# Stick-breaking heads between the projection blocks, and two weight splits per layer boundary on POOL

### Which function is being tuned?

```python
def stick_breaking_mixer(xn, w_qkv, w_o):
    b, s, _ = xn.shape
    qkv = (xn @ w_qkv).reshape(b, s, 3, SB_HEADS, SB_HEAD_DIM)
    q, k, v = [qkv[:, :, i].transpose(0, 2, 1, 3).astype(jnp.float32) for i in range(3)]
    ...
        z = jnp.einsum('bhqd,bhkd->bhqk', qb, k) * scale
        mask = key_pos[None, :] < q_pos[:, None]
        log_beta = jax.nn.log_sigmoid(z)
        log_1m_beta = jnp.where(mask, jax.nn.log_sigmoid(-z), 0.0)
        suffix = lax.cumsum(log_1m_beta, axis=3, reverse=True) - log_1m_beta
        weights = jnp.where(mask, jnp.exp(log_beta + suffix), 0.0)
        return jnp.einsum('bhqk,bhkd->bhqd', weights, v)

def second_block(x, ...):
    h = x
    for i in range(DEPTH_2):
        xn = rms_norm_2(h, norm_gains[i, 0])
        ...
        h = h + rms_norm_2(m, norm_gains[i, 1])
        f = squared_relu_mlp(rms_norm_2(h, norm_gains[i, 2]), ffn_w_up[i], ffn_w_down[i])
        h = h + rms_norm_2(f, norm_gains[i, 3])
    return h
```

### What does the change do?

The 19 steps of a head each become, for a pair of heads, a "logits", a "suffix" and a "mixv" (value products) step, and these stand between the query and key blocks and the two halves of the second value block. The logits bank moves from the four work banks to the four accumulator banks (ACC), the value products from ACC to work banks. Weights of the heads have eight places in place of four. In "post", POOL makes the low halves of the second and third of the next four weight tiles, between its two inverse roots. It concerns seven of the eight posts.

```diff
@@ -166,14 +166,25 @@
     for layer in range(4):
         add("norm", 2 + 2 * layer, 4 if layer == 1 else 2)
         if layer in (0, 3):
-            add("nblk", ("sv", 0), 4, 4, layer // 3)
+            which = layer // 3
+            add("nblk", ("sv", 0), 4, 4, which)
             add("scales", layer, 1)
-            for d in ("sq", "sk"):
-                for c in range(4):
-                    add("tblk", (d, c), 1, 2, layer // 3)
-            add("nblk", ("sv", 1), 2, 4, layer // 3)
-            for h in range(SBH + 3):
-                add("sb", h, h < SBH, 0, layer // 3)
+            add("tblk", ("sq", 0), 1, 2, which)
+            add("tblk", ("sk", 0), 1, 2, which)
+            add("logits", 0, 0, 0, which)
+            for c in range(1, 7):
+                add("tblk", (("sk", "sq")[c % 2], (c + 1) // 2), 1, 2, which)
+                add("suffix", c - 1, 0, 0, which)
+                if 0 <= c - 2 < 4:
+                    add("mixv", c - 2, 1, 0, which)
+                add("logits", c, 0, 0, which)
+            add("nhalf", ("sv", 0), 2, 2, which)
+            add("suffix", 6, 0, 0, which)
+            add("logits", 7, 0, 0, which)
+            add("nhalf", ("sv", 1), 0, 2, which)
+            add("suffix", 7, 0, 0, which)
+            for c in range(4, 8):
+                add("mixv", c, 1, 0, which)
         elif layer == 1:
             for d in ("cc", "cu", "cb"):
                 for c in range(4):
...
@@ -483,7 +502,11 @@
         HID = area(0, NT, 512)
 
         QT, KT, VT = area(0, KC, S), area(2048, KC, S), area(4096, NT, D)
-        AB, LN, SPB, WX = (area(6144 + 1536 * i, 4, 384) for i in range(4))
+        AB, LN, SPB, WX0 = (area(6144 + 1536 * i, 4, 384) for i in range(4))
+        WX1 = XS[:].rearrange("p a b -> p (a b)")[:, 0:1536].rearrange("p (a b) -> p a b", a=4)
+
+        def weights_of(h):
+            return (WX0, WX1)[h // 4 % 2][:, h % 4, :]
 
         CB, HP, CV = area(0, KC, S), area(2048, KC, 258), area(4112, KC, S)
 
...
@@ -624,12 +647,12 @@
                 tile_wait(act, k - SPL, it, per)
             act.copy(whi[:, k % SPL, :], raw[:, k % RAW, :]).then_inc(hi_made, 1)
 
-        def make_lo(k, it=None, per=None):
-
-            dve = nc.vector
+        def make_lo(k, it=None, per=None, eng=None):
+
+            eng = nc.vector if eng is None else eng
             n = 0 if it is None else it * per["tiles"]
-            dve.wait_ge(hi_made, n + (k + 1))
-            dve.tensor_tensor(wlo[:, k % SPL, :], raw[:, k % RAW, :],
+            eng.wait_ge(hi_made, n + (k + 1))
+            eng.tensor_tensor(wlo[:, k % SPL, :], raw[:, k % RAW, :],
                               whi[:, k % SPL, :].bitcast(F32), ALU.subtract).then_inc(lo_made, 1)
 
         FFN_PER = {"tiles": 8, "used": 7, "unit": 1}
...
@@ -686,6 +709,12 @@
                 n = roots.get(s.name, 0)
                 if s.name == "norm":
                     n = {0: 2, 2: 1, 6: 1, 8: 1}.get(s.arg, 0)
+                if s.name == "post" and s.arg != ("ffn", 3):
+                    inv_sqrt(1)
+                    pool.wait_ge(lo_made, s.k + 1)
+                    for k in (s.k + 1, s.k + 2):
+                        make_lo(k, eng=pool)
+                    n -= 1
                 for _ in range(n):
                     inv_sqrt({"dtok": 16, "dnorm": 8, "norm": 1 if s.arg == 0 else NT}.get(s.name, 1))
                 if s.name == "norm":
...
@@ -1003,29 +1031,26 @@
                     split.upto(s.k + 4)
                     for t in range(NT):
                         h_wait()
-                elif s.name == "sb":
-                    h = a
-                    if h < SBH:
-                        if h == 0:
-                            act.preload_act_table_set("natural_log_exp_and_others")
-                        b = h % 4
-                        full_wait(act, u)
-                        link(act.activation(AB[:, b, :], bank(u)[:, 0:384], ACT.Abs))
+                elif s.name == "logits":
+                    if a == 0:
+                        act.preload_act_table_set("natural_log_exp_and_others")
+                    for b in (2 * a % 4, 2 * a % 4 + 1):
+                        act.wait_ge(logits_full, SBH * s.sb + 2 * a + b % 2 + 1)
+                        link(act.activation(AB[:, b, :], ACC[:, b, 0:384], ACT.Abs))
                         sync()
                         link(act.activation(AB[:, b, :], AB[:, b, :], ACT.Exp, scale=-1.0))
                         sync()
                         tell_dve(act.activation(LN[:, b, :], AB[:, b, :], ACT.Ln, bias=1.0))
-                        z_units[h] = u
-                    if 2 <= h < SBH + 2:
+                elif s.name == "suffix":
+                    for h in (2 * a, 2 * a + 1):
                         nz += 1
                         act.wait_ge(z_full, nz)
-                        w = z_units[h - 2]
-                        act.activation(WX[:, (h - 2) % 4, :], bank(w)[:, 0:384], ACT.Exp)\
-                            .then_inc(done[w % WB], 1)
-                    if h >= 4 and h % 2 == 0:
-                        c = (h - 4) // 2
-                        act.wait_ge(sums_full, 8 * s.sb + c + 1)
-                        act.copy(OTh[:, c, :], ACC[:, c % 4, 0:S]).then_inc(hi_out, 1)
+                        act.activation(weights_of(h), ACC[:, h % 4, 0:384], ACT.Exp).then_inc(logits_free, 1)
+                elif s.name == "mixv":
+                    ev_hi(u, OTh[:, a, :], bank(u)[:, 0:S])
+                elif s.name == "nhalf":
+                    for t in range(NT if a[1] else 0):
+                        ev(u - NT + t, VT[:, t, 512:1024], scale=HS[:, 0, t:t + 1])
                 elif s.name == "gates":
                     act.preload_act_table_set("natural_log_exp_and_others")
                     for t in range(NT):
...
@@ -1520,7 +1548,8 @@
                     nx += kind == "a"
                 elif s.name == "wout":
                     if a in (1, 4):
-                        pe.wait_ge(sums_free, 8 * (1 + a // 4))
+                        pe.wait_ge(logits_free, SBH * (1 + a // 4))
+                        wait_units(mixed)
                     rows_acc(XT if a == 0 else OT, range(KC), s.k, True, True, x_waits=a in (0, 2),
                              norm=1 + 2 * a if a else None, mixed=(u - 4, u - 2) if a == 3 else None)
                 elif s.name == "router":
...
@@ -1644,44 +1673,47 @@
                                          YG[:, g, 512 * c:512 * c + 512], g == 0, g == NG)
                         ins.then_inc(acc_full, 1)
                     nacc += 1
-                elif s.name == "sb":
-                    h, layer_sb = a, s.sb
-                    if h == 0:
-                        for x in steps:
-                            if x.name in ("tblk", "nblk") and x.arg[0][0] == "s" and x.sb == layer_sb:
-                                wait_units(units_of(x))
-                    if h < SBH:
-                        r, c = 64 * (h % 2), h // 2
-                        begin(u)
-                        b = bank(u)
-                        mm(b[:, 0:S], KT[r:r + 64, c, 0:P], QT[r:r + 64, c, :], True, True)
-                        mm(b[:, S:S + P], KT[r:r + 64, c, P:S], QT[r:r + 64, c, P:S], False, True,
+                elif s.name == "logits":
+                    if a == 0:
+                        pe.wait_ge(h_ready, nh)
+                        mixed = []
+                    for x in steps:
+                        if x.name == "tblk" and x.arg in (("sq", a // 2), ("sk", a // 2)) and x.sb == s.sb:
+                            done_wait(pe, x.u)
+                    pair = [(64 * (h % 2), ACC[:, h % 4, :]) for h in (2 * a, 2 * a + 1)]
+                    if a >= 2:
+                        pe.wait_ge(logits_free, SBH * s.sb + 2 * a - 2)
+                    for r, b in pair:
+                        mm(b[:, 0:S], KT[r:r + 64, a, 0:P], QT[r:r + 64, a, :], True, True)
+                    for r, b in pair:
+                        mm(b[:, S:S + P], KT[r:r + 64, a, P:S], QT[r:r + 64, a, P:S], False, True,
                            skip_group_check=True)
-
+                    for r, b in pair:
                         mm(b[:, 0:P], IDB[:], DROP[:], False, True, skip_group_check=True)
-                        fin(mm(b[:, S:S + P], IDB[:], DROP[:], False, True, skip_group_check=True), u)
-                        z_units[h] = u
-                    if 2 <= h < SBH + 2:
+                        mm(b[:, S:S + P], IDB[:], DROP[:], False, True, skip_group_check=True)\
+                            .then_inc(logits_full, 1)
+                elif s.name == "suffix":
+                    for h in (2 * a, 2 * a + 1):
                         nlogs += 1
                         pe.wait_ge(logs_ready, nlogs)
-                        b, sp = bank(z_units[h - 2]), SPB[:, (h - 2) % 4, :]
+                        b, sp = ACC[:, h % 4, :], SPB[:, h % 4, :]
```

(70 more changed lines are left out.)

### Where does the old version spend its time?

How to read it: one execution, slowest core, us unless ns; L and a number is a source line. 1 busy time by engine, 2 the same in 40 slices (tenths; PEclk the granted TensorE clock), 3 DMA queues, 4 the chain that set the end, 5 groups by cost and what they waited for, 6 DMA issues and landing times. The chain is left out here.

```text
span 2101.0 us, 28283 instructions
## 1 busy us (share of the span) xinstructions
PE 1921.9 (91%) x10026; PEld 1621.6 (77%) x10026; DVE 1234.7 (59%) x1693; ACT 1067.7 (51%) x1520; POOL 38.1 (2%) x53
## 2 busy tenths in 40 slices
PE   5969989889999879989997989998989998998998
PEld 4858978778888759768877968877868887876886
DVE  6666655669989835255545755555555555426554
ACT  5434445457777723754444454445444444465443
POOL 0000000000000000000000000000000000000000
PEclk9979999889999989899998999999999999999999
DMA  9535553439989925045543545544336554504552
GB/s 349 111 108 169 183 171 103 139 138 373 370 312 375 364 70 183 19 155 186 189 160 130 191 154 187 184 146 140 128 122 204 187 187 139 165 31 149 182 189 70
DMA packets 104176, 373.55 MB, mean 178 GB/s; under 512 B 12952, under 2 KB 13408, under 8 KB 104082
## 3 DMA queue, kind: packets, MB, share of 16 engines
q1 hardware_dynamic: 100866, 362.29, 49.9%
q0 software_dynamic: 3216, 9.97, 2.1%
HBM read 369.06 MB, written 3.15 MB: 177 GB/s over the span
## 5 line engine op out<-in xcount | busy, mean ns | idle before, releaser
L632 DVE TENSOR_TENSOR s_wlo<-s_raw,s_whi 128x1024 fp32r<-128x1024 f32 x684 | 822.5, 1223 | 564.3 <-ACT s_whi L625 561.6
L625 ACT CAST s_whi<-s_raw 128x1024 fp32r<-128x1024 f32 x684 | 705.7, 1051 | 658.2 <-PE work L1176 442.0
L1176 PE MATMUL work<-s_whi,s_xth 128*128 128x512 f32 x928 | 373.3, 402 | 38.9 <-DVE s_wlo L632 24.3
L1176 PE MATMUL work<-s_wlo,s_xth 128*128 128x512 f32 x928 | 364.8, 393 | 0.0
L1176 PE MATMUL work<-s_whi,s_xtl 128*128 128x512 f32 x928 | 364.4, 393 | 0.0
L1176 PE MATMUL acc<-s_whi,s_oth 128*128 128x512 f32 x768 | 302.7, 394 | 19.5 <-DVE s_otl L1842 17.7
L1176 PE MATMUL acc<-s_whi,s_otl 128*128 128x512 f32 x768 | 301.6, 393 | 0.0
L1176 PE MATMUL acc<-s_wlo,s_oth 128*128 128x512 f32 x768 | 301.5, 393 | 0.0
L1176 PEld LDWEIGHTS work<-s_whi,s_xth 128*128 128x128 f32 x928 | 175.8, 189 | 87.0 <-DVE s_wlo L632 28.9
L1176 PE MATMUL work<-s_xth,s_whi 128*128 128x256 f32 x800 | 234.4, 293 | 5.5 <-issue 2.7
L1176 PE MATMUL work<-s_xtl,s_whi 128*128 128x256 f32 x800 | 231.4, 289 | 0.0
(11 more groups left out here) (256 smaller groups left out, 1720.4 us busy)
## 6 DMA issues: line engine op xcount, KB each, us to landing
s_raw<-in_weights SPq DMA_DIRECT2D x684, 512.0 KB, 3.9
s_gb<-in_brow POOLq DMA_DIRECT2D x12, 512.0 KB, 4.9
bias_rows<-s_arena POOLq DMA_DIRECT2D x1, 2048.0 KB, 46.6
s_h<-in_x SPq DMA_DIRECT2D x1, 1024.0 KB
s_arena<-bias_rows POOLq DMA_DIRECT2D x2, 512.0 KB, 4.7
out<-s_h SPq DMA_DIRECT2D x2, 512.0 KB, 2.6
s_cst<-in_cst SPq DMA_DIRECT2D x1, 964.0 KB
s_arena<-bias_rows POOLq DMA_DIRECT2D x2, 256.0 KB, 3.5
```

The costliest lines, as they stand in the source:

```text
L625: act.copy(whi[:, k % SPL, :], raw[:, k % RAW, :]).then_inc(hi_made, 1)
L632: dve.tensor_tensor(wlo[:, k % SPL, :], raw[:, k % RAW, :], whi[:, k % SPL, :].bitcast(F32), ALU.subtract).then_inc(lo_made, 1)
L1176: return pe.matmul(o, lhs, rhs, start=start, stop=stop, **kw)
```

### What were the times without the change?

| what | value |
|---|---|
| time, median of 3 | 2108.67 us (2104.8 to 2109.57) |
| profiled execution: time, span | 2102.93 us, 2101.0 us |
| busy: PE, DVE, ACT, POOL | 1921.9, 1234.7, 1067.7, 38.1 us |
| mean granted clock of TensorE | 0.957 of full speed |
| high-half splits (ACT L625), 684 | 705.7 us, 1051 ns each |
| low-half splits (DVE L632), 684 | 822.5 us, 1223 ns each |
| first abs of head 0 (layer 0), last abs of a head (layer 3) | start 842.8 us, start 1870.8 us |
| TensorE's waits for low-half splits, 765 us to the end | 24.3 us, in 16 waits, the longest 1.8 |
| its waits for the low half of the normed state, same stretch | 11.3 us, in 12 waits |

### What was predicted before the run?

TensorE was taken to set the time in the head stage. Gains of 19 (start and idle), 10 (overlap) and 7 us (boundaries), less 8 of waits, net 28 us, gave 2081 us, range 2066 to 2097.

### Faster or slower?

The edit saved 1.5% of the run time.

The changed kernel took 2073.85 us (median; 2070.96 to 2078.48), the kernel before in the same comparison 2107.35 us. The ratio is 0.9845, with a 95% interval from 0.982 to 0.987. The times of one and the same kernel spread over some 20 us in this study (25 executions of the kernel before: 2094.56 to 2114.05 us), so differences are taken from medians and from stretches of the traces.

What follows compares the result with a forecast made beforehand.

Steps and rivals of the forecast that it cites:

- the overlap: Stick-breaking heads: paired logits in different row halves overlap on TensorE, some 0.6 us for each of 16 pairs, 10 us.
- the new place of the heads: Two stick-breaking layers: heads between projection blocks take back 19 us of slow clock and idle time, less 8 us of waits.
- The slow start and the idle time ahead of it: Start of the head stage: 6.9 us lost to low clock, 9.5 with TensorE's idle time, 19 us in two layers.
- new waits: Waits at first logits, three freshly evicted key blocks and the tail: 4 us a layer, 8 us given back.
- placement and overlap: Stick-breaking layers: 19 us taken back at the stage start and 10 us from paired logits, added as separate gains.
- The boundaries: Seven layer boundaries: two splits of 1.22 us leave VectorE's chain for POOL, 1 us gained at each, 7 us.
- The feared late root: Layer boundaries: the second root waits behind POOL's splits; in the slower case this costs 1 us a boundary.
- The way to the slower side: Weight tiles held up 2 us in 16 pairs, no logits overlap, late root at boundaries: 2129 us; chance of slower 0.06.

### Why was the prediction right in its total, and where its terms were off?

The prediction had 28 us less, 2081 us; measured were 33.5 us less in the first comparison (2107.35 to 2073.85) and 28.0 in the second (2102.04 to 2074.07), inside the range. That the total came so near is in part luck: by the traces the overlap was worth 17 us and not 10, and the new place of the heads, after its own costs, 2 us and not 11; the two errors nearly cancel.

The main cause is the paired heads between the projection blocks: with them alone, all weight splits left on VectorE, the kernel took 2083.1 us against 2102.0 before, 18.9 us of the 28.0. The other 9.0 us came with the two splits on POOL. The heads need both halves of their change: with the same matmuls, but the logits issued one head after the other, the kernel took 2098.8 us, and with the pairs after all the blocks 2093.2 us, in place of 2074.1.

**Neighbouring logits overlap in the array: right, and too small.** The prediction took 0.6 us a pair, 10 us. A pair's whole time on TensorE fell from 4.8 to 3.72 us, 17 us for 16 pairs. The step that was mis-sized is this term: one head's whole logits, 0.9 us, went under the other's, where the prediction set 0.6, and the suffix sums of two heads, now without a break between them, take 845.33 - 843.48 = 1.85 us in place of twice 1.03. With the same matmuls issued one head after the other, from the first logits of a pair to the next block took 2.00 us in place of 1.06, and the kernel 2098.8 us in place of 2074.1. The signs were in the profile before: two heads' value products, in different column halves, 768 columns, took as long as one head's logits of 384. The Trainium skill, TensorE: Matmul & The Clock Gate, section "Part 3: Packing small matmuls — row/col tiling", says that matmuls in distinct row groups or column groups of the array run at the same time; these traces agree, 0.92 us for one head's logits and 0.92 for two.

**The slow start and the idle time ahead of it are taken back, 19 us, for 8 us of new waits: the net 11 us was too much.** The granted clock in layer 0's head stage was 0.53 and 0.69 for the first 18 us before; after the change it is 0.90 and 0.93 for 20 us and full through the rest of the heads, so 6.9 - 1.7 = 5.2 us came back. But TensorE's waits in that mixer rose from 6.8 to 11.1 us, 4.3 us. The net is 0.9 us a layer, not 5.5. Two terms were mis-sized: the clock gave back 5.2 of 6.9 us, and the new waits, set at 4 us a layer, came to 11.1 - (6.8 - 2.6) = 6.9 us. The largest of them, 3.1 us ahead of the first pair, takes back the 2.6 us of idle time that was counted as gained, and for the same reason: a block has to be evicted first, and the engine that evicts it has weight splits to make before that, VectorE 2.3 us of them now, ScalarE one of 1.04 us before the change. With the overlap, 8 x 1.08 + 0.9 = 9.5 us in layer 0, where the mixer went from 152.5 to 142.9 us.

**That placement and overlap are two terms of a sum: wrong.** The prediction added them as if each could be had alone. The mixer of layer 0, which holds no boundary, shows it best, in single traced executions: 152.5 us before, 150.2 with the POOL part alone on the old heads (this mixer is the same in both, so 2.3 us is spread), 152.3 with the heads between the blocks but the logits in turn, 149.5 with pairs that overlap but stand after all blocks, and 142.9 with both. The medians of the whole kernel, all with the POOL part, say the same less sharply: 2106.2 us with neither, 2098.8 with the new place alone, 2093.2 with the overlap alone, 2074.1 with both. So 7.4 and 13.0 us for one alone, and 32.2 for both; part of each is the granted clock, whose means were 0.950, 0.9555, 0.9565 and 0.9595. Without the blocks between, a pair takes 5.17 us, set by a loop of ScalarE's work on the pair and the banks it frees; the 3.72 us of TensorE don't show. Between the blocks, ScalarE works under the block's matmuls and TensorE's 3.72 us are what counts. With the logits in turn these are 4.66 us (848.18 to 852.84), nearly the 4.8 of before; the waits between the blocks are the same 11 us, and in that trace the clock gave back less (0.77 and 0.89 from 790 to 810 us and 0.83 from 860 to 870, 5.1 us lost against 1.7). Up to the first logits at 796 us the two kernels do the same, so part of that is chance of the execution.

**The boundaries, 7 us: right with the new heads, measured 9.0.** Two splits of 1.21 us left VectorE's chain between the first and the second row tile; that chain went from 12.10 to 10.75 us, and was 1.3 to 1.6 us shorter at each of the seven boundaries. The feared late root didn't come: POOL was done with both splits (2.4 us each) 0.3 us before it was asked for. On the old heads the same edit gave nothing, so the gain isn't one that the boundaries give by themselves. The Trainium skill, GPSIMD Engine Reference, section "4.1 Engine selection", says that elementwise work with two inputs is about 2x slower on GPSIMD than on VectorE; the trace agrees, 2395 ns against 1223 ns for the same split.

**The way to the slower side** had ScalarE and VectorE holding up weight tiles by 2 us a pair, logits that don't overlap and a late root on POOL. None came. No wait for a weight split appears between the heads in layer 0; TensorE's waits there are for evicted blocks and for what the trace calls issue, 11.1 us in the whole mixer. The order of VectorE's work costs time the other way round: the splits hold up an eviction.

**What stays open.** The POOL part alone in the kernel before gave no gain (ratio 1.0023, 0.999 to 1.0055), though its waits shrank by 6 us; its executions had a mean granted clock of 0.950 against 0.957. With the new heads it gave 9.0 us, at 0.958 to 0.961, against 0.960 to 0.964 without it. Why the clock fell so far in the one kernel and hardly in the other isn't shown: only the quickest of those ten executions left a trace. Open is also which of two things takes the overlap away when the logits go one head after the other, the order of the products or the whole-array masks between them. The value products before, two of one head and then two of the other with no mask between, already took 0.88 us for 768 columns, which speaks for the masks.

### What carries over to other kernels?

Matmuls that use half of the array's rows or columns can gain when the other half's stand right beside them in the queue: here two heads' logits in alternation took the time of one, and with the masks of the first head between them they didn't. Look in the profile for a neighbouring case that already overlaps, and count the whole pair, not the matmul alone. But a faster burst on TensorE is worth something only if the engine that feeds it has its work hidden elsewhere: ask for each of the two measures what it would give without the other before adding them. And idle time ahead of a stage that waits for a fresh eviction may move with the stage's first use, as it did here (2.6 us before, 3.1 after); look at what the evicting engine does first.

### What did the runs show that was not expected?

One unchanged program spreads by 20 us from execution to execution on one chip: 25 executions of the kernel before took 2094.56 to 2114.05 us, and their mean granted clock went with it, from 0.962 to 0.952. Without the POOL part the changed kernel kept within 2079.8 to 2085.9 us, at 0.960 to 0.964. A change of 9 us in the engines' work could vanish under this in one kernel (the POOL part on the old heads, 0.950) and show in full in another (2083.1 to 2074.1 us).
